# Three tall chunks in a row, then the light chunks of the half group, in the mixer schedule of a hybrid trunk

**Trace summary.** The page is one execution under the profiler, slowest core; times in us unless marked ns, Lnnn a source line. Parts: engine busy times, 40 slices in busy tenths (PEclk is TensorE's granted clock), DMA queues, the critical chain, the costliest instruction groups (busy, mean ns, idle before and its releaser), DMA issues.

```text
span 942.3 us, 10850 instructions; the slowest of 8 cores (6.4 to 942.3 us)
## 1 busy us (share of the span) xinstructions
PE 855.2 (91%) x4546; PEld 454.2 (48%) x4546; DVE 329.8 (35%) x525; ACT 240.3 (26%) x343; POOL 3.0 (0%) x15
## 2 busy tenths in 40 slices
PE   7899999999999999999999999889787877787776
PEld 5665666656766666557666534223222222432222
DVE  5776366466473673554746511010000000000001
ACT  5544254244342454342423200010000100000000
POOL 1000000000000000000000000000000000000000
PEclk9999999999999999999999999979999999999999
DMA  8999999988988888989897799999999999999995
GB/s 346 421 420 417 413 369 341 347 306 330 362 324 322 314 343 330 348 317 355 304 354 272 286 421 425 428 427 427 428 428 427 428 428 429 427 428 426 430 425 216
DMA packets 37503, 353.08 MB, mean 375 GB/s; under 512 B 4168, under 2 KB 4168, under 8 KB 5712
## 3 DMA queue, kind: packets, MB, share of 16 engines
q1 hardware_dynamic: 37440, 352.35, 93.1%
q10 hardware_dynamic: 16, 0.05, 0.0%
HBM read 351.86 MB, written 0.52 MB: 374 GB/s over the span
## 4 chain that ended last, share of the span: by engine, by line
PE 65%; DMA 32%; DVE 1%; SPq 1%; issue 1%; ACT 0%; DVEq 0%; ACTq 0%
DMA ring_sb<-weights 32%; PE wide_ps L604 32%; PE tall_ps L644 17%; PE tall_ps L646 8%; PE tall_ps L664 3%; PE turn_ps L563 2%; PE y_ps L743 1%; PE turn_ps L717 1%; PE turn_ps L761 0%; PE turn_ps L775 0%; SPq L490 0%; PE turn_ps L724 0%; DVE w_lo_sb L1074 0%; PE tall_ps L689 0%; ACT w_hi_sb L816 0%
## 5 line engine op out<-in xcount | busy, mean ns | idle before, releaser
L644 PE MATMUL tall_ps<-x_hl_sb,w_hi_sb 128*128 128x512 f32 x640 | 231.5, 404 | 2.2 <-DVE w_lo_sb L1074 2.1
L604 PE MATMUL wide_ps<-ring_sb,x_t_sb 128*64 128x512 f32 (+1 forms) x768 | 162.8, 570 | 39.3 <-DMA ring_sb<-weights 37.9
L646 PE MATMUL tall_ps<-x_hl_sb,w_lo_sb 128*128 128x256 f32 x640 | 179.6, 281 | 0.0
L1074 DVE TENSOR_TENSOR w_lo_sb<-ring_sb,w_hi_sb 128x1024 fp32r<-128x1024 f32 (+1 forms) x98 | 117.1, 1214 | 112.5 <-ACT w_hi_sb L816 111.9
L644 PEld LDWEIGHTS tall_ps<-x_hl_sb,w_hi_sb 128*128 128x128 f32 x640 | 120.2, 188 | 61.9 <-issue 34.1
L604 PE MATMUL wide_ps<-ring_sb,x_own_sb 128*64 128x512 f32 x640 | 144.8, 597 | 0.0
L604 PEld LDWEIGHTS wide_ps<-ring_sb,x_t_sb 128*64 128x64 f32 x768 | 54.8, 138 | 144.8 <-issue 96.2
L646 PEld LDWEIGHTS tall_ps<-x_hl_sb,w_lo_sb 128*128 128x128 f32 x640 | 120.8, 189 | 0.0
L816 ACT ACTIVATE w_hi_sb<-ring_sb 128x1024 fp32r<-128x1024 f32 (+1 forms) x98 | 100.3, 1046 | 49.4 <-PE tall_ps L646 39.3
L604 PE MATMUL wide_ps<-ring_sb,hidden_t_sb 128*64 128x512 f32 (+2 forms) x368 | 80.2, 579 | 24.0 <-DMA ring_sb<-weights 24.0
L604 PEld LDWEIGHTS wide_ps<-ring_sb,x_own_sb 128*64 128x64 f32 x640 | 42.9, 136 | 80.7 <-issue 79.6
(11 more groups left out here) (168 smaller groups left out, 546.6 us busy)
## 6 DMA issues: line engine op xcount, KB each, us to landing
ring_sb<-weights SPq DMA_DIRECT2D x83, 2048.0 KB, 25.6
ring_sb<-weights SPq DMA_DIRECT2D x165, 1024.0 KB, 15.2
x_raw_sb<-x_win SPq DMA_DIRECT2D x4, 512.0 KB, 5.5
ring_sb<-weights SPq DMA_DIRECT2D x1, 576.0 KB, 5.5
x_own_sb<-x_own SPq DMA_DIRECT2D x1, 536.0 KB, 16.4
ring_sb<-weights SPq DMA_DIRECT2D x1, 512.0 KB, 24.1
ring_sb<-weights SPq DMA_DIRECT2D x2, 256.0 KB, 24.3
out<-res_sb SPq DMA_DIRECT2D x2, 256.0 KB, 2.1
```

The source lines that it names most:

```text
L604: mm = pe.matmul(wide(w)[OWN * j:OWN * j + OWN, first:first + n], stationary(w, PER * k + i), weights[:, at:at + n], start=k == 0 and i == ...
L644: pe.matmul(bank, hi[:, cols], x.rearrange("p o t -> p (o t)"), start=m == 0 and k == 0, stop=False, skip_group_check=True)
L646: mm = pe.matmul(bank[:, 0:SEQ], lo[:, cols], x[:, 0, :], start=False, stop=m == 1 and k == KT // 2 - 1, skip_group_check=True)
L1074: V.tensor_tensor(lo_of(chunk_of[chunk])[:, cols], weights[:, cols], high(index, m)[:, 0:cols.stop - cols.start].bitcast(F32), ALU.subtrac ...
```

**Old kernel.**

- time, median of 3 runs: 946.33 us (946.19 to 946.45)
- profiled execution, span of the slowest core (6): 942.3 us
- TensorE matmul busy: 855.2 us (91%)
- VectorE / ScalarE busy: 329.8 us (35%) / 240.3 us (26%)
- HBM read, mean rate: 351.86 MB, 374 GB/s
- chain that ended last: PE 65%, DMA 32%
- granted TensorE clock, core 6: 0.994
- run of two light chunks on TensorE (242.70 us on): 3.65 us
- run of three light chunks (261.24 us on): 5.37 us
- split tall chunk, first matmul to the next step's (254.53 us on): 5.76 us
- attention scores on TensorE (249.91 us on): 1.11 us

**Computes.**

```python
proj = x @ w_in
z, xbc, dt, q, k, v, ga, gb = split(proj)
xbc = silu(causal_depthwise_conv(xbc, conv_w, conv_b))     # 4 taps, 4096 + 2*1024 columns
xs, bm, cm = split(xbc)
y = ssd_chunked(xs, softplus(dt + dt_bias), -exp(a_log), bm, cm) + d_skip * xs
y_ssd = rms_norm_by_group(y * silu(z)) * ssd_norm_w
y_att = sliding_window_sink_attention(q, k, v, sinks)
h = (sigmoid(ga) * (y_ssd @ w_pa) + sigmoid(gb) * (y_att @ w_pb)) @ w_o
x = layer_norm(alpha * x + h)
return layer_norm(alpha * x + (silu(x @ w_gate) * (x @ w_up)) @ w_down)
```

**Modification.**

`RUN` is 3. The light chunks are emitted behind features 2 and 5 alone, as many at a time as stood behind three features before: 8 and 8 in group 0, 7 and 7 in groups 1 to 5, 6 and 7 in groups 6 and 7. Tall chunks, convolutions, extras and splits keep their order among themselves. Since the weights are packed by the same list, the loads change their order with it.

```diff
--- before.py
+++ after.py
@@ -78,6 +78,7 @@
 PIECES = 4
 HALVES = 3
 WARM = 5
+RUN = 3
 LIGHTS = [16, 14, 14, 14, 14, 14, 13, 13]
 
 
@@ -192,7 +193,8 @@
                 add(kind, *details, turns=turns)
             if f == 0:
                 add("tall_split", *following)
-            lights(LIGHTS[g] * (f + 1) // FEATS - LIGHTS[g] * f // FEATS)
+            if f % RUN == RUN - 1:
+                lights(LIGHTS[g] * (f + 1) // FEATS - LIGHTS[g] * (f + 1 - RUN) // FEATS)
 
     part = TILES * PART_K // PER
     rest = len([w for w, c in wide if w < W_O]) - part - at[0]
```

**Predicted.** TensorE was taken to set the pace in the mixer, with DMA the pace behind it. Terms 9 + 11.5 + 3 - 7 gave about 16, less 4 for the early part: plus 12, so 958 us, range 947 to 968.

**Outcome.** Slower: a run takes 4.7% more time than it did.

| | before | after |
|---|---|---|
| time, median of 5 runs | 946.33 us | 993.54 us |
| ratio, 95% interval | | 1.0472 (1.044 to 1.0504) |
| span of the profiled execution, slowest core | 942.3 us (core 6) | 991.8 us (core 2) |
| granted TensorE clock, that core | 0.994 | 0.969 |
| TensorE start of the last `y` | 549.81 us | 597.30 us |

One run of the five after took 1039.29 us, with the cores of one die at a lower clock; the ratio leaves it out, and the median of the other four is 992.46 us. The kernel is 4.7% slower by the ratio. Of the 49.5 us between the two spans, 47.5 arise before the last `y` (the product that closes the mixer, the stage of the 8 groups), so in the mixer, and 2.0 behind it.

A forecast was written before the change was run, and what follows sets the result against it.

The forecast's parts named there:

- The direction: Whole kernel: slower, chance 0.84, against 0.06 for the same and 0.10 for faster.
- the main mechanism: Mixer: without light chunks between tall chunks, TensorE stalls until the next tall chunk's split has made its low half.
- waits for low halves, first three features of a group: Ahead of feature 2: stalls of 0.7 to 1.5 us in about five groups, some 4 in group 0; about 9 us.
- waits for low halves, last three features: Last three tall chunks of each group: 10 us in three even groups, 1.5 in odd groups; 11.5 us.
- fewer switches between tall and light work: Mixer: 32 fewer switches, each run costing 0.2 us beyond its chunks; 6 to 8 us back, 7 in the sum.
- stalls absorbed in the early part: Early part, where DMA is near its limit and absorbs stalls: 4 us taken off.
- end of the mixer: Five more light chunks behind the last tall one, 1.8 us each on TensorE but 2.46 at 427 GB/s: 3 us later.
- the step sizes: Group 0: they stand ahead of the split of feature 2; a stall of some 4 us.
- the groups with a y norm: Even groups: split ready 11 us behind feature 3's end, TensorE stalled 3.3 us, in three groups; 10 us.
- The other groups: Odd groups, last three features: no y norm, about 0.3 us lost each, 1.5 in all.
- time lost on TensorE in the mixer moves the end one for one: Mixer: TensorE sets the pace and the bytes stay the same, so each microsecond lost there delays the end equally.

**Why the prediction was wrong.**

Forecast were 958 us with a range of 947 to 968; measured were 993.54, against 946.33 before. The direction was right, and so was the main mechanism, waits of TensorE for low halves. The size was a quarter of the true one: plus 12 in place of plus 47.

**The cause.** The mixer works through 8 groups of six tall chunks, features 0 to 5, and every engine works through one list of steps. The low half of a tall chunk's weights is made by VectorE behind the convolution and the extras of the chunk before. Light chunks, which need only landed weights, kept TensorE busy meanwhile. Without them it waited 41.2 us for low halves in place of 2.1, and behind the long waits it ran at half clock. With two steps moved (the split of feature 2 ahead of the convolution, the y norm behind the next split) and the three tall chunks still in a row, the kernel took 957.51 us: 36 of the 47 us were that order and what hangs on it, and not the grouping by itself.

**The step that failed: the waits were sized at half of what they were, and the sum had no term for the clock.** Term by term, in us, up to the end of the kernel:

| term | forecast | measured |
|---|---|---|
| waits for low halves, first three features of a group | 9 | 17.8 |
| waits for x transposes ahead of `y` | none | 2.1 |
| waits for low halves, last three features | 11.5 | 21.3 |
| half clock behind the waits | none | 13.2 |
| fewer switches between tall and light work | -7 | -6.9 |
| stalls absorbed in the early part | -4 | 0 |
| end of the mixer | 3 | 2.0 |
| sum | 12.5 | 49.5 |

The forecast sum was rounded to 12; the measured one is the difference of the two profiled spans. Of the 37 us between them the waits are 20.7, the clock 13.2 and the early part 4, less 1 at the end. The waits are measured in the trace. The clock is a difference of medians, 993.54 against 980.35 us, from a run with unused matmuls in the six longest waits (it adds work); with 992.46 for 993.54 it is 12.1, and by the spans of the two profiled executions 14.0. The switches are worked out: a run of seven light chunks takes 12.24 us where runs of two, two and three took 12.67, so 0.43 for two switches fewer, and there are 32 fewer. The trace bears out the sum of both: up to the last `y` TensorE is busy for 6.3 us more, and 13.2 less 6.9 is 6.3. That it fits to a tenth is luck, as the clock is known to a microsecond or so.

**The clock.** The prediction named the waits and let them cost their own length. The profile before had the granted clock at 1.00 in every full stretch of the mixer, and the forecast did not ask what would become of it with TensorE idle for 3 us and more. In group 4 the engine waited 4.40 us, and the next 5.6 us ran at 0.50, 1.2 GHz. The Trainium skill, "TensorE: Matmul & The Clock Gate", section "HAM oscillation — how this bites in real kernels", describes a kernel that waits between bursts of matmuls and starts each burst at half clock again. The trace agrees: behind waits of 9.17, 4.40 and 4.84 us the first matmul took 0.70 to 0.77 us in place of 0.47.

**The first half, forecast 9 us, measured 17.8 and 2.1 ahead of y.** The forecast had TensorE busy with 5 to 6 us of other work before feature 2, and the low half ready 6.7 us behind the end of feature 0. In groups 1 and 3 that held: they waited 1.45 and 1.29 us, and groups 2, 4 and 6, with y in between, not at all. Groups 5 and 7 have no scores and no y at that place. In group 7 TensorE had only 3.9 us of work and waited 2.34. In group 5 it had 4.8 us, and the low half was ready only after 8.2, since ScalarE loaded a table for 1.28 us ahead of the SiLU; it waited 3.52. In group 0 the step sizes were put at some 4 us of waiting; they are 21 small operations of VectorE, from 54.79 to 63.3 us, and the wait was 9.17. The run with only these halves in a row took 966.73 us, 20.7 more.

**The second half, forecast 11.5 us, measured 21.3.** The moment at which the split is ready was right in the groups with a y norm: in group 4, 11 us behind the end of feature 3, measured 360.2 to 371.4. TensorE was there 6.8 us behind that end and not 7.7, since its transposes take 1 us and not 2, so it waited 4.4 to 4.8 in place of 3.3, three times. The other groups, put at 0.3 each, waited 0.86 to 1.6 each: in group 5, for one, the split was ready 7.8 us behind the end and TensorE was there after 6.5, not 7.7. One more wait, 1.28 us, stood ahead of feature 4 of group 3. The run with this half alone took 972.45 us, 26.4 more, of which 4.3 are waits for late loads on its slowest core.

**The 4 us taken off for the early part.** The prediction held that where DMA is near its limit, stalls are absorbed. They were not: from 60 to 120 us the rate fell from 416 to 316 GB/s, and the other terms leave nothing over. A wait of 9 us in which the ring fills up is a wait of the loads too.

**What held.** The end of the mixer: put at 3 us later for the five more light chunks behind the last tall one, measured 2.0 from the last `y` to the end. The switches: put at 6 to 8 us back, 6.9 by the rows. That time lost on TensorE in the mixer moves the end one for one: 47.5 us there, 49.5 at the end.

**What stays open.** With both steps moved 11.5 us remain. The rows of that run name 8.5 of waits for low halves beyond those of before, 2.2 at the decay sums of group 0 and 2.2 ahead of `y`, 2 for the end, less 6.9 for the switches, which is 8; the rest would be the clock, at 0.94 from 60 to 120 us, but that share was not measured by itself. Nor does anything show why the same wait lowers the clock on one core and not on another.

**What to carry to other kernels.**

Filler work on the bounding engine between two consumers is slack for whatever prepares the second one. Before it is moved, follow the preparing engine's program order from the earlier consumer's end to the moment the next input is ready, and the bounding engine's from the same end to the moment it asks, both to a few tenths of a microsecond for each stage, and subtract: an error of 1 us in either was paid here in up to sixteen places. Then look at each wait of several microseconds on TensorE as two costs, the wait and the slower matmuls behind it.

**What the runs showed of the hardware that was not expected.**

- Work that nobody uses made a kernel faster: 108 matmuls of 512 columns more, 13.2 us less (993.54 to 980.35), because the granted clock stayed at 1.00 from 60 to 600 us and the idle time was there anyway.
- Behind a wait the clock stays low for a while although TensorE is fully busy: 5.6 us at 0.50 in group 4, about the time of a whole tall chunk, in which half of one was done.
- The same wait does not always lower it. Ahead of feature 2 of group 7, core 2 waited 2.34 us and the clock stood at 0.50 over the 4 us behind the wait (538.8 to 542.8 us); core 4 waited 2.35 us and it stayed at 1.00 (533.6 to 537.6 us). Ahead of feature 2 of group 5 it fell on cores 0 and 4, but on core 4, after 3.52 us, only behind the first matmul (0.48 us), and on core 0, after 3.51 us, before it (0.77 us). Over the whole kernel the cores' spans follow their clocks: 984.1 us at 0.978, 991.8 at 0.969. The Trainium skill, "TensorE: Matmul & The Clock Gate", section "What's actually happening", says that the place at which the clock switches varies from run to run of the same work. The trace agrees in that two cores with the same wait differ.
- A step that waits for a load holds up what stands behind it on its engine: in the kernel before with one split placed earlier, ScalarE stood 13.66 us on one core and TensorE 7.1. The Trainium skill, "TensorE: Matmul & The Clock Gate", section "Architectural detail: the array is 16× 32×32, not 1× 128×128" calls ScalarE and VectorE strictly first in, first out. The trace agrees: the copy that TensorE's transposes needed came only behind the late split, at 131.55 us.
